# Small tables ahead of x: every large SBUF tile of a two-layer diffusion block starts at a multiple of 2048 bytes

## The chip, the core and the metric

The kernel runs on one core of a Trainium2 chip. The metric is the device time of one execution in microseconds (us), taken as the median of three runs. All tables of weights stream from HBM during the run; activations stay in SBUF, the on-chip memory of 128 partitions, throughout.

## The reference

Two layers over 256 latent and 256 context tokens of width 1024. Each layer is a half-step SwiGLU, a mixer of three parallel branches (pooling, bidirectional gated DeltaNet, attention), and a second half-step SwiGLU, each with a normalization ahead of it that is shifted, scaled and gated from a conditioning vector. In the second layer the context tokens stop after the mixer's keys and states.

```python
D_MODEL, SEQ, CTX_LEN, DEPTH, D_FF = 1024, 256, 256, 2, 2816

def ffn_sublayer(s, m, g_norm, w_in, w_out):
    h = modulate(rmsnorm(s, g_norm), m[0], m[1])
    return s + FFN_RES * m[2] * swiglu(h, w_in, w_out)

def trunk_layer(x, xc, mod, mod_c, p, ctx_out):
    ...
    x = ffn_sublayer(x, mx[0:3], p["norm_ffn1"], p["w_ffn1_in"], p["w_ffn1_out"])
    xc = ffn_sublayer(xc, mc[0:3], p["norm_ffn1"], p["w_ffn1_in"], p["w_ffn1_out"])
    x, xc = mixer_sublayer(x, xc, mx[3:6], mc[3:6], p, ctx_out)
    x = ffn_sublayer(x, mx[6:9], p["norm_ffn2"], p["w_ffn2_in"], p["w_ffn2_out"])
    if ctx_out:
        xc = ffn_sublayer(xc, mc[6:9], p["norm_ffn2"], p["w_ffn2_in"], p["w_ffn2_out"])
    return x, xc
```

## The kernel before

**Products.** All dense products work on tiles of 128 channels by up to 512 tokens (latent 0 to 255, context 256 to 511). To keep more digits than one pass gives, each factor is split into an upper and a lower half (`_hi`, `_lo`, type float32r) and a product of a 128 x 128 block of weights is three matmuls: upper by upper (line 2034), upper weights by lower rows (line 2035), lower weights by upper rows (line 2036). The weights are the stationary operand, loaded ahead of every matmul; the moving operand is one row of `h` (the normalized input) or of `a` (the hidden layer, or what goes into a merge or output product), 512 or 256 elements of 4 bytes in each partition.

```python
def products(out, rows_hi, rows_lo, j, k, i, n, first, last):

    wh, wl = w_hi[:, j % RING, k * P:(k + 1) * P], w_lo[:, j % RING, k * P:(k + 1) * P]
    c = n if isinstance(n, slice) else slice(0, n)
    pe.matmul(out, wh, rows_hi[:, i, c], start=first, stop=False)
    pe.matmul(out, wh, rows_lo[:, i, c], start=False, stop=False)
    return pe.matmul(out, wl, rows_hi[:, i, c], start=False, stop=last)
```

**Weights.** Blocks of up to 8 x 128 columns pass through a ring of four: SyncE's queue loads one into `raw` when TensorE has done with the one four before, ScalarE casts it to `w_hi` (line 824), VectorE subtracts in place, `w_lo` = `raw` - `w_hi` (line 1448), and signals TensorE. `raw` and `w_lo` are the same memory.

**Stages.** In order: SwiGLU of layer 0 (up: 22 pairs of 48 matmuls with `h` moving, then down: 8 output tiles of 66 matmuls with `a` moving, the last of them in two halves of 256 tokens), the mixer of layer 0 (its projections and 24 gate tiles have `h` moving, its merge and output products have `a` moving; the gates fill the time between small dependent matmuls of the DeltaNet), two more SwiGLUs, the mixer of layer 1, and the last SwiGLU. Merge, output and last SwiGLU of layer 1 have the latent tokens alone, 256 columns. One projection of the mixer (lines 2174 to 2176, 24 matmuls a layer) has `h` moving and its own weights `ba_hi` and `ba_lo` stationary. The small matmuls of the DeltaNet, of attention and of pooling take plain float32 operands from tiles of the mixer (`um`, `xm`, `vd_nat`, `y`, `tm`, `amT`, `qkm` and others). Beside the SwiGLUs VectorE also forms the modulation vectors from streamed rows (line 1480).

**Where the tiles lie.** SBUF tiles are given addresses in the order in which they are declared, each from the next multiple of 32 bytes; all partitions have the same layout. A tile that was closed gives its place to the next one. The addresses in the program before, in bytes from the start of a partition, with what is left over a multiple of 2048:

| tiles | first address | mod 2048 | mod 64 |
|---|---|---|---|
| x, h_hi, h_lo, raw and w_lo, w_hi, ada, buf_a, buf_b, rms, inv, consts | 16512 (x) to 118912 (consts) | 128 | 0 |
| masks, c_wide | 120448 | 1664 | 0 |
| small tables (ones, eps_col, ..., scale_first) | 128640 to 130464 | various | 0 or 32 |
| mod_rest, mod, gain | 130528 to 132704 | various | 32 |
| a_hi, a_lo, ada_first; qkvT; ba_raw, ba_hi, ba_lo; k_nat, amT, tm, qkm, q_dec, em, eg, wT, state | 133088 (a_hi), 178144 (a_lo) | 2016 | 32 |
| conv, kT, v_nat, pool_nat, pool_mats, prob, probT | 149536 on | 32 | 32 |
| um, xm, vd_nat, y | 194496 on | 1984 | 0 |

A row of 512 elements has 2048 bytes and a block of weights 512, so all rows of one tile have the same remainder, and the weight blocks one of four.

Of the kernel before, what the change touches and what calls it, by code (L numbers as in the profile page):

```python
# [13 lines left out]
P = 128  # L14
D = 1024
KD = D // P
# [3 lines left out]
DEPTH = 2  # L20
# [36 lines left out]
N_VEC = 131  # L57
# [69 lines left out]
def build_program(nc, a):  # L127
    with ExitStack() as ctx:
        def sb(name, shape, dt=F32, at=ctx):
            return at.enter_context(nc.sbuf_tensor(name, shape, dt))  # L130
# [12 lines left out]
                return self.before[layer] + n  # L143


        x = sb("x", [P, KD, TOK])
        with ExitStack() as s:
            gate_in = sb("gate_in", [P, 4, 3, TOK], at=s)
# [16 lines left out]
        ident_r = masks_r[:, C_IDR - N_KEEP:C_IDR - N_KEEP + P]  # L165
        masks = sb("masks", [P, N_CONST - N_KEEP])
        gate_sums = nc.dram_tensor("gate_sums", (DEPTH, N_GATE, P, TOK), F32, kind="Internal")
        ones = sb("ones", [P, P])
        eps_col = sb("eps_col", [P, 1])
        one_col = sb("one_col", [P, 1])  # L170
        vecs = sb("vecs", [P, DEPTH, N_VEC])
        nfin = sb("nfin", [P, KD])
        c_in = sb("c_in", [P, KD, 2])
        c_act = sb("c_act", [P, KD, 2])
        ada_sum = sb("ada_sum", [P, 4])
        scale_first = sb("scale_first", [P, KD, 2])
        mod_rest = sb("mod_rest", [P, ADA_REST // 2, 4])
        mod = sb("mod", [P, DEPTH, ADA, 2])
        gain = sb("gain", [P, DEPTH, 3, KD, 2])
# [2485 lines left out]
```

## Time and profile before

| what | value |
|---|---|
| runs | 2309.74, 2313.53, 2316.89 us; median 2313.53 |
| profiled execution, span | 2314.8 us, 33776 instructions |
| TensorE busy, matmuls | 2216.4 us (96%), 12654 |
| VectorE, ScalarE, GpSimd busy | 1371.3, 885.8, 218.8 us |
| moved by DMA | 303.86 MB, mean 131 GB/s |
| mean granted TensorE clock | 0.980 |

The profile is of one execution on the only core. Its span runs from the first to the last instruction; what lies around the span is not shown, and the span is 1.3 us over the median of the runs. Matmuls are pipelined: the profile gives a matmul of 512 columns some 390 ns, but the next one begins after some 230, so the rate of a stage is read from the distance between starts and not from the duration.

### The profile page before, as it was taken

The page shows a single profiled execution, that of the slowest core. Times are in us where ns is not written, and L with a number is a line of the kernel's source. Part 1 is how long each engine was busy: PE and PEld are TensorE (multiplying, and loading weights), DVE is VectorE, ACT ScalarE, POOL GpSimd, SP SyncE. Part 2 cuts the span into 40 slices and gives each one's busy share as a digit, 9 for nine tenths or more (in the row PEclk, how much of TensorE's full clock was granted, in tenths as well). Part 3 has the DMA queues.
Part 4 walks back from the last instruction along what each step waited for, and adds up shares of the span by engine and source line. Part 5 has one row for each costly group of instructions (what it writes and reads, how often), then busy time and mean ns, then how long its engine had stood idle before and what let it go on. Part 6 is the DMA issues. An engine that isn't in the chain of part 4 may idle for free.

```text
span 2314.8 us, 33776 instructions
## 1 busy us (share of the span) xinstructions
PE 2216.4 (96%) x12654; PEld 1859.2 (80%) x12654; DVE 1371.3 (59%) x2301; ACT 885.8 (38%) x1375; POOL 218.8 (9%) x287
## 2 busy tenths in 40 slices
PE   6999999999999999999999999999999998898998
PEld 3888878987558777888887888888889777788998
DVE  4778876533456457478875256655256555665554
ACT  3433312533444325342322253332244552355553
POOL 0001112000001200301101100000110001101001
PEclk8999999999999999999999999999999999899999
DMA  6455554422112205345554344444333311144555
GB/s 260 154 190 197 189 180 128 134 82 83 41 41 69 69 28 202 117 164 197 189 189 124 96 127 148 145 140 141 94 127 119 107 51 54 58 162 146 181 174 153
DMA packets 96912, 303.86 MB, mean 131 GB/s; under 512 B 10672, under 2 KB 17328, under 8 KB 95920
## 3 DMA queue, kind: packets, MB, share of 16 engines
q1 hardware_dynamic: 77520, 232.96, 30.9%
q0 software_dynamic: 18720, 69.21, 8.8%
q8 instruction: 68, 1.11, 0.2%
q10 hardware_dynamic: 576, 0.34, 0.0%
q14 instruction: 28, 0.23, 0.0%
HBM read 291.99 MB, written 10.49 MB: 131 GB/s over the span
## 4 chain that ended last, share of the span: by engine, by line
PE 56%; DVE 4%; ACT 2%; DMA 1%; issue 1%; DVEq 0%; ACTq 0%; SPq 0%
PE ps L2034 16%; PE ps L2036 16%; PE ps L2035 16%; DVE w_lo L1448 1%; PE ps L2285 1%; PE ps L2306 1%; PE ps L2400 1%; PE ps L2403 1%; PE ps L2411 1%; PE ps L2470 0%; PE ps L2472 0%; PE ps L2222 0%; PE ps L2294 0%; DMA raw<-in_w_down 0%; ACT w_hi L824 0%
## 5 line engine op out<-in xcount | busy, mean ns | idle before, releaser
L2034 PE MATMUL ps<-h_hi,w_hi 128*128 128x512 f32 (+1 forms) x2176 | 777.4, 357 | 30.5 <-DVE w_lo L1448 13.4
L2036 PE MATMUL ps<-h_hi,w_lo 128*128 128x512 f32 (+1 forms) x2176 | 760.2, 349 | 0.0
L2035 PE MATMUL ps<-h_lo,w_hi 128*128 128x512 f32 (+1 forms) x2176 | 760.1, 349 | 0.0
L1448 DVE TENSOR_TENSOR w_lo<-raw,w_hi 128x1024 fp32r<-128x1024 f32 (+2 forms) x416 | 476.1, 1148 | 468.8 <-ACT w_hi L824 463.4
L824 ACT ACTIVATE w_hi<-raw 128x1024 fp32r<-128x1024 f32 (+2 forms) x416 | 404.7, 975 | 624.1 <-DMA raw<-in_w_down 317.2
L2034 PEld LDWEIGHTS ps<-h_hi,w_hi 128*128 128x128 f32 x2176 | 417.7, 192 | 120.6 <-issue 42.5
L2036 PEld LDWEIGHTS ps<-h_hi,w_lo 128*128 128x128 f32 x2176 | 417.9, 192 | 51.9
L2035 PEld LDWEIGHTS ps<-h_lo,w_hi 128*128 128x128 f32 x2176 | 418.4, 192 | 48.4
L2034 PE MATMUL ps<-a_hi,w_hi 128*128 128x512 f32 (+1 forms) x1050 | 362.1, 345 | 10.6 <-DVE buf_b L1911 4.4
L2036 PE MATMUL ps<-a_hi,w_lo 128*128 128x512 f32 (+1 forms) x1050 | 360.9, 344 | 0.0
L2035 PE MATMUL ps<-a_lo,w_hi 128*128 128x512 f32 (+1 forms) x1050 | 359.3, 342 | 0.0
L1480 DVE CUSTOM_DVE_ANT_0 ps<-ada,c_wide 128x1024 f32<-128x1024 f32 x256 | 319.3, 1247 | 7.7 <-DMA ada<-in_w_ada_t 2.6
L2034 PEld LDWEIGHTS ps<-a_hi,w_hi 128*128 128x128 f32 x1050 | 197.2, 188 | 40.3 <-DVE buf_b L1911 6.5
L2035 PEld LDWEIGHTS ps<-a_lo,w_hi 128*128 128x128 f32 x1050 | 197.3, 188 | 26.6
L2036 PEld LDWEIGHTS ps<-a_hi,w_lo 128*128 128x128 f32 x1050 | 197.7, 188 | 25.4
L722 POOL DMA_DIRECT2D ada<-in_w_ada_t x128 | 67.9, 530 | 799.8 <-DVE ada_sum L1480 792.6
L943 ACT ACTIVATE a_hi<-buf_b 128x512 f32 (+3 forms) x88 | 51.0, 579 | 203.9 <-DVE buf_b L1466 203.9
L1471 DVE TENSOR_TENSOR a_lo<-buf_b,a_hi 128x512 f32 (+3 forms) x88 | 54.7, 622 | 26.2 <-ACT a_hi L943 26.1
L684 POOL TENSOR_TENSOR buf_a<-x 128x512 f32<-128x512 f32 (+1 forms) x34 | 45.4, 1335 | 248.9 <-DVE x L1454 248.6
L1454 DVE SCALAR_TENSOR_TENSOR x<-ps,mod,x 128x256 f32<-128x256 f32 (+1 forms) x68 | 30.4, 479 | 56.6 <-PE ps L2036 56.5
L1466 DVE TENSOR_TENSOR buf_b<-buf_a,ps 128x512 f32<-128x512 f32 (+1 forms) x88 | 54.1, 614 | 9.3 <-PE ps L2036 9.3
L939 ACT ACTIVATE buf_a<-ps 128x512 f32<-128x512 f32 (+1 forms) x88 | 47.2, 537 | 12.5 <-PE ps L2036 12.0
(259 smaller groups left out, 1822.8 us busy)
## 6 DMA issues: line engine op xcount, KB each, us to landing
raw<-in_w_up SPq DMA_DIRECT2D x176, 512.0 KB, 3.8
ada<-in_w_ada_t POOLq DMA_DIRECT2D x128, 512.0 KB, 3.9
raw<-in_w_down SPq DMA_DIRECT2D x64, 384.0 KB, 3.2
raw<-in_w_gate SPq DMA_DIRECT2D x48, 512.0 KB, 3.5
raw<-in_w_down SPq DMA_DIRECT2D x64, 320.0 KB, 2.9
raw<-in_w_proj SPq DMA_DIRECT2D x32, 512.0 KB, 3.3
raw<-in_w_merge SPq DMA_DIRECT2D x16, 512.0 KB, 3.7
raw<-in_w_out SPq DMA_DIRECT2D x16, 512.0 KB, 3.3
```

The lines of the kernel that those rows point to most:

```text
L684: link(pool.tensor_tensor(buf_a[:, 1, 0:n], xk, xk, ALU.mult))
L722: pool.dma_start(ada[:, j, :], a["w_ada_t"][ADA_FIRST - KD + 2 * r + j]).then_inc(s_ada[j], 16)
L824: return act.activation(w_hi[:, j % RING, 0:cols], raw[:, j, 0:cols], ACT.Copy)
L939: act.activation(buf_a[:, j, 0:n], ps[:, 2 * j, 0:n], ACT.Silu).then_inc(s_silu, 1)
L943: act.activation(a_hi[:, q, 0:n], buf_b[:, j, 0:n], ACT.Copy).then_inc(s_ahi, 1)
L1448: vec.tensor_tensor(w_lo[:, j % RING, 0:cols], raw[:, j, 0:cols], w_hi[:, j % RING, 0:cols].bitcast(F32), ALU.subtract).then_inc(s_lo, 1)
L1466: vec.tensor_tensor(buf_b[:, j, 0:n], buf_a[:, j, 0:n], ps[:, 2 * j + 1, 0:n], ALU.mult).then_inc(s_mul, 1)
L1471: vec.tensor_tensor(a_lo[:, q, 0:n], buf_b[:, j, 0:n], a_hi[:, q, 0:n].bitcast(F32), ALU.subtract).then_inc(s_alo, 1)
L1480: vec.tensor_tensor_reduce(ps[:, 6:8, :].rearrange("p b n -> p (b n)"), ada[:, j, :], c_wide[:, i, :], 1.0, 0.0, ALU.mult, ALU.add, ada_su ...
L2034: pe.matmul(out, wh, rows_hi[:, i, c], start=first, stop=False)
L2035: pe.matmul(out, wh, rows_lo[:, i, c], start=False, stop=False)
L2036: return pe.matmul(out, wl, rows_hi[:, i, c], start=False, stop=last)
```

## The change

The nine small tables move from behind the masks to the front of the memory, with a filler of 8 elements behind them. With their rounding they take 512 + 32 + 32 + 1056 + 32 + 64 + 64 + 32 + 64 bytes and the filler 32, together 1920, so `x` begins at 16512 + 1920 = 18432 = 9 x 2048. Everything from `x` to the masks moves up by 1920 bytes: the remainder 128 becomes 0 for `x`, `h`, both weight rings, `ada`, `buf_a`, `buf_b`, `rms`, `inv` and `consts`. All that was declared behind the tables moves up by the filler's 32 bytes: `a_hi`, `a_lo`, `ada_first`, `ba_hi`, `tm` and the others at 2016 go to 0, those at 32 to 64, and `um`, `xm`, `vd_nat` and `y` from 1984 to 2016. No instruction, wait, transfer or order changes.

```diff
+        ones = sb("ones", [P, P])
+        eps_col = sb("eps_col", [P, 1])
+        one_col = sb("one_col", [P, 1])
+        vecs = sb("vecs", [P, DEPTH, N_VEC])
+        nfin = sb("nfin", [P, KD])
+        c_in = sb("c_in", [P, KD, 2])
+        c_act = sb("c_act", [P, KD, 2])
+        ada_sum = sb("ada_sum", [P, 4])
+        scale_first = sb("scale_first", [P, KD, 2])
+        sb("pad_rows", [P, 8])
         x = sb("x", [P, KD, TOK])
...
         gate_sums = nc.dram_tensor("gate_sums", (DEPTH, N_GATE, P, TOK), F32, kind="Internal")
-        ones = sb("ones", [P, P])
-        eps_col = sb("eps_col", [P, 1])
-        one_col = sb("one_col", [P, 1])
-        vecs = sb("vecs", [P, DEPTH, N_VEC])
-        nfin = sb("nfin", [P, KD])
-        c_in = sb("c_in", [P, KD, 2])
-        c_act = sb("c_act", [P, KD, 2])
-        ada_sum = sb("ada_sum", [P, 4])
-        scale_first = sb("scale_first", [P, KD, 2])
         mod_rest = sb("mod_rest", [P, ADA_REST // 2, 4])
```

## Rows read from the trace of the kernel before

**Rows 1.** The page's chain that ended last, shares of the span by engine.
```profile
PE 56%; DVE 4%; ACT 2%; DMA 1%; issue 1%; DVEq 0%; ACTq 0%; SPq 0%
```

**Rows 2.** Matmul groups by form: line, engine, operation, tiles, shapes, count, busy, mean ns.
```profile
L2034 PE MATMUL ps<-h_hi,w_hi 128*128 128x512 f32 x1296 | 514.7, 397 | 6.5 <-DVE h_lo L1356 4.4 <-DVE w_lo L1448 2.0
...
L2034 PE MATMUL ps<-h_hi,w_hi 128*128 128x256 f32 x880 | 262.7, 299 | 24.1 <-DVE w_lo L1448 11.4 <-DVE h_lo L1408 6.0 <-DVE h_lo L1356 4.6
...
L2036 PE MATMUL ps<-a_hi,w_lo 128*128 128x512 f32 x566 | 224.8, 397 | 0.0
...
L2034 PE MATMUL ps<-a_hi,w_hi 128*128 128x256 f32 x484 | 138.4, 286 | 5.1 <-DVE buf_b L1911 2.4 <-DVE a_lo L1914 1.6 <-DVE w_lo L1448 0.3
```

**Rows 3.** Timeline, up stage, h moving: first and last of 46 matmuls (start, duration, us).
```profile
89.68 0.39 PE L2035 MATMUL ps<-h_lo,w_hi 128*128 128x512 f32 x1
...
99.88 0.39 PE L2035 MATMUL ps<-h_lo,w_hi 128*128 128x512 f32 x1
```

**Rows 4.** Timeline, down stage, a moving: first and last of 45 matmuls.
```profile
334.72 0.39 PE L2034 MATMUL ps<-a_hi,w_hi 128*128 128x512 f32 x1
...
344.98 0.40 PE L2036 MATMUL ps<-a_hi,w_lo 128*128 128x512 f32 x1
```

**Rows 5.** Timeline, merge of layer 0, a moving: first and last of 44 matmuls.
```profile
877.82 0.39 PE L2036 MATMUL ps<-a_hi,w_lo 128*128 128x512 f32 x1
...
887.85 0.39 PE L2034 MATMUL ps<-a_hi,w_hi 128*128 128x512 f32 x1
```

**Rows 6.** Timeline, small projection, h moving and ba stationary: first and tenth.
```profile
457.52 0.39 PE L2174 MATMUL ps<-h_hi,ba_hi 128*128 128x512 f32 x1
...
459.62 0.40 PE L2174 MATMUL ps<-h_hi,ba_hi 128*128 128x512 f32 x1
```

**Rows 7.** Timeline, last SwiGLU, 256 columns: h, 85 matmuls, and a, 86 matmuls.
```profile
2219.82 0.28 PE L2034 MATMUL ps<-h_hi,w_hi 128*128 128x256 f32 x1
...
2229.89 0.28 PE L2034 MATMUL ps<-h_hi,w_hi 128*128 128x256 f32 x1
...
2279.75 0.28 PE L2034 MATMUL ps<-a_hi,w_hi 128*128 128x256 f32 x1
...
2289.94 0.29 PE L2035 MATMUL ps<-a_lo,w_hi 128*128 128x256 f32 x1
```

**Rows 8.** Windows: busy us (count) of PE, PEld, DVE, ACT, POOL; granted clock, DMA share, GB/s.
```profile
298.00:330.00 32.00, 28.91 (x123) 22.73 (x122) 24.66 (x40) 5.99 (x8) 5.18 (x7) 1.00 0.57 178
890.00:910.00 20.00, 19.39 (x83) 15.65 (x84) 18.98 (x20) 12.26 (x12) 0.00 (x0) 1.00 0.54 181
1010.00:1200.00 190.00, 190.00 (x840) 157.34 (x839) 157.24 (x235) 58.07 (x72) 19.06 (x37) 1.00 0.56 197
1230.00:1320.00 90.00, 90.00 (x387) 72.39 (x387) 32.09 (x45) 18.19 (x23) 15.86 (x11) 1.00 0.36 100
```

**Rows 9.** Waits of TensorE, us 298 to 427: total, times, longest.
```profile
PE ps L2034 <- DVE w_lo L1448: 3.1, 2, 2.5
```

**Rows 10.** Matmul groups by form: the largest of six on um, xm, vd_nat, y.
```profile
L2411 PE MATMUL ps<-xm,um 128*128 128x128 f32 x192 | 25.3, 281 | 0.0
```

**Rows 11.** Timeline, DeltaNet, float32 matmuls: four groups in sequence.
```profile
1934.84 1.06 PE L2403 MATMUL ps<-tm,amT 128*128 128x128 f32 x8
1935.73 1.04 PE L2400 MATMUL ps<-consts,tm 128*128 128x128 f32 x8
...
1937.50 2.10 PE L2411 MATMUL ps<-xm,um 128*128 128x128 f32 x16
1939.44 1.04 PE L2400 MATMUL ps<-consts,tm 128*128 128x128 f32 x8
```

**Rows 12.** Windows of the start, two of those that DMA fills (columns of rows 8).
```profile
15.00:20.00 5.00, 5.00 (x12) 0.89 (x10) 0.00 (x0) 0.00 (x0) 0.00 (x0) 1.00 1.06 426
...
30.00:35.00 5.00, 5.00 (x25) 5.00 (x25) 4.75 (x9) 0.39 (x1) 0.00 (x0) 0.50 1.02 409
```

**Rows 13.** Window at a stage change, h moving, 256 columns (columns of rows 8).
```profile
432.00:439.00 7.00, 6.40 (x30) 6.40 (x31) 2.58 (x5) 3.34 (x7) 0.00 (x0) 0.53 0.73 250
```

## The prediction, made before the changed kernel was run

> **What bounds the kernel now.** I read the page's busy times first, then its chain, then the matmul groups by form, and last the timeline of single stages. TensorE is busy 96% of the span by the table above and has the only large share of the chain [rows 1], so a change that adds no instruction can only count through the rate of the matmuls or through a wait of TensorE. The groups by form say which matmuls these are [rows 2]: each row stands for one of the three lines of a product, so 512 columns of `h` come 3 x 1296 = 3888 times, 256 columns of `h` 3 x 880 = 2640 times, 512 columns of `a` 3 x 566 = 1698 times, 256 columns of `a` 3 x 484 = 1452 times. The mean durations there are no help, since neighbours overlap; the reader should take the distance between starts.
>
> That distance is the finding. With `h` moving, 45 steps take 99.88 - 89.68 = 10.20 us, 226.7 ns each [rows 3]. With `a` moving, 44 steps take 10.26 us, 233.2 ns [rows 4], and in the merge of layer 0, another stage with other blocks and other neighbours, 43 steps take 10.03 us, 233.3 ns [rows 5]. Shape, weights ring, clock and busy share are alike; the address is not: `h` lies 128 past a multiple of 2048, `a` 2016 past one, that is, half way into 64 bytes. The third case turns the operands round: `h` is moving, but the stationary `ba` lies at 2016, and 9 steps take 2.10 us, 233.3 ns [rows 6]. So one operand at 2016 goes with some 6.6 ns more per matmul of 512 columns, whichever operand it is. With 256 columns nothing of it is left: 84 steps of `h` take 10.07 us and 85 of `a` 10.19 us, 119.9 ns both [rows 7].
>
> **The change, part by part.** Nothing is added or removed; each part is a set of addresses.
>
> (1) `a` goes from 2016 to 0, the weights from 128 to 0. Both are then alike in their remainder, as `h` and the weights are today. Whether the 6.6 ns come from `a` starting inside 64 bytes or from the two operands being differently placed, both reasons are gone. Worth 1698 x 6.6 = 11.2 us, if `a` takes the pace of `h`. I see no row for a start at exactly 0; the nearest are the ones at 128 and at 2016, so 226.7 and 233.3 bound it, and I take 226.7, since a start at 0 is like 128, and unlike 2016, in being a multiple of 128, and the two operands are alike as in rows 3.
>
> Most of this lies on the path. In the second SwiGLU's down stage TensorE is busy in every one of 90 us [rows 8], and the first and third run the same loop. What is late next there is VectorE, which has 32 of these 90 us to do and so is far off; in the up stage it runs beside TensorE at 226.7 ns with 157 of 190 us busy and holds nothing up [rows 8]. Not covered are the first down stage's first 32 us, where TensorE waits 3.1 us for weights that VectorE splits late [rows 9], and 890 to 910 us, where VectorE is busy 18.98 of 20 us with gates and merges [rows 8]. These two windows hold 123 + 83 = 206 matmuls, or 206 x 6.6 = 1.4 us that may turn into waits for VectorE. I take half, 0.7 us.
>
> (2) `ba` goes from 2016 to 0: 48 matmuls x 6.6 = 0.3 us gained, bounds 0 and 0.3.
>
> (3) `h` and the weights go from 128 to 0. The two column counts give the price of a column: (226.7 - 119.9) / 256 = 0.417 ns, so 512 columns alone are 213.6 ns and both counts carry the same 13.1 ns on top. If a start at 128 caused some of that, up to 13.1 x 3888 = 51 us could come off the wide `h` matmuls; and if 0 were as bad as 2016, 6.6 x 3888 = 25.7 us would be added. I take nothing: the on-top is equal for 512 columns, which run over a multiple of 2048 when they start at 128, and for the first 256, which do not; and the weight blocks, of which one in four runs over such a multiple, show no step of their own in the even 226.7 ns [rows 3].
>
> (4) `um`, `xm`, `vd_nat` and `y` go from 1984 to 2016, the other mixer tiles from 2016 to 0 or 32 to 64. The matmuls on those four are six groups, 560 matmuls together, the largest of 192 [rows 10]. The trace has both kinds side by side at one clock: eight of `tm` and `amT`, which lie at 2016, take 1935.73 - 1934.84 = 0.89 us, 111 ns each, and sixteen of `xm` and `um`, at 1984, take 1.94 us, 121 ns with the change of stage in them [rows 11]. The one placed worse is not the slower one. Nothing, then, with bounds of 560 x 6.6 = 3.7 us either way, since more tiles gain that remainder than lose it.
>
> (5) All DMA targets move too. Transfers are hidden except at the start, where 5 to 40 us are filled with them at 426 GB/s at best and 409 later [rows 12]. If the better figure held for the 35 us, 35 x 17 / 426 = 1.4 us would be saved; the same loss is possible. I take nothing.
>
> (6) The stage changes come a few us earlier, and the granted clock may fall in other places. At a mean granted clock of 0.53 one such stretch, at the lower level of 1.2 GHz for most of it, let 30 matmuls through in 6.40 us [rows 13], which at 119.9 ns would take 3.6 us: 2.8 us for one stretch more or less. I take nothing, and 2.8 us for the range.
>
> Sum: -11.2 + 0.7 - 0.3 = -10.8 us. The profiled span of 2314.8 us becomes 2304.0; it stands 1.3 us over the median of the runs, so the median goes from 2313.5 to 2302.7 us, 0.47% less.
>
> **The rivals.** *The address is not the reason.* The 6.6 ns could belong to the stages of `a` by themselves, to the shorter blocks of the down stage for example, and the change would do nothing: 2313.5 us. For it speaks that no row here has `a` at another address. Against it speaks that the merge works on full blocks, and that `h` slows down by the same 6.6 ns beside `ba`, in a stage between two that run at the faster pace [rows 5, 6]. That VectorE takes the gain instead is bounded by the 1.4 us of (1) and leaves the sign alone.
>
> The Trainium skill, SBUF — State Buffer, section Door 1, states that SBUF has 16-byte cachelines and that each access that crosses to a new line pays a penalty. By that rule alone 128, 2016 and 0 are equally good starts, being multiples of 16, and the time would stay at 2313.5 us. The difference between rows 3 and rows 4 does not agree with it as the whole account.
>
> *A start at 0 is better than one at 128.* Then (3) pays: if half of the 13.1 ns on the wide matmuls goes, 3888 x 6.6 = 25.7 us for `h` and another 11.2 for `a`, and the time is 2302.7 - 36.9 = 2265.8 us. Against it stand the equal extras of both column counts.
>
> *A start at 0 is worse than one at 128* (the slower side). Place: every wide matmul whose row and weights both begin at a multiple of 2048. Price: the nearest one that the trace has for a placement, 6.6 ns. On `h` that is 25.7 us, while `a` gains nothing because it keeps its 233.3: 2313.5 + 25.7 = 2339.2 us. With `a` gaining as in (1), it decides as soon as 10.8 / 25.7 = 42% of the `h` matmuls pay it. For it speaks only that no row shows a start at 0; against it that `x`, `h`, weights and buffers already share one remainder, so no two of them become more alike than they are.
>
> **How the numbers follow.** Forecast 2302.7 us: chance 0.73. No effect: 0.12. Better at 0: 0.09. Worse at 0: 0.06. A measurement of this kernel can tell 0.3%, about 6.9 us, from no change; the three runs alone lie 7 us apart. The forecast's own spread is the sum of the small terms, +3.7, +2.8, +1.4 and +0.7 upward and the same downward, seldom all at once: 2297 to 2308. The range reaches from 2296 us to the no-effect case at 2313 us, and leaves the two cases of a start at 0 (0.15) outside. Faster by over 0.3% means under 2306.6 us: nine tenths of the forecast's chance, 0.66, and all of the better-at-0 case, together 0.75. Within 0.3%: 0.07 + 0.12 = 0.19. Slower: 0.06.
>
> **What would show it.** In the changed kernel's timeline, 44 steps of `a` in the first down stage should take 9.98 us instead of 10.26, and 43 steps of the merge 9.75; 45 steps of `h` should still take 10.20 us, nine of `ba` 2.04, and the 256-column steps 119.9 ns. The second down stage's window of 90 us should count some 398 matmuls, not 387. Waits of TensorE on line 1448 in the first down stage may grow from 3.1 to about 4 us. The prediction is wrong if `a` keeps its 233.3 ns, if the pace of `h` moves either way, or if the pace comes as told and the span does not follow.

## The result, and the profile after

The changed kernel takes 2302.17 us (median of six runs, 2300.28 to 2311.86), the kernel before 2315.16 us (six runs, 2309.74 to 2316.89). The ratio is 0.9955, with a 95% interval of 0.9939 to 0.9971. The forecast was 2302.7 us, 10.8 us less; measured are 13.0 us less between the medians, and the interval stands for 6.7 to 14.1 us.

The lines of the changed kernel's file stand one further down: 2035 to 2037 are the three matmuls of a product, 1449 is VectorE's split. The page's chain has the same shares as in [rows 1]:

```profile
PE 56%; DVE 4%; ACT 2%; issue 1%; DMA 1%; DVEq 0%; ACTq 0%; SPq 0%
```

The timeline of TensorE in the changed kernel (start, duration in us, line): first and last of 46 matmuls of the first up stage, of 45 of the first down stage, of 46 of the merge, of the first 23 of the small projection's 24, and of 86 each with `h` and `a` in the last SwiGLU, in this order.

```profile
90.68 0.39 PE L2036 MATMUL ps<-h_lo,w_hi 128*128 128x512 f32 x1
...
100.88 0.39 PE L2036 MATMUL ps<-h_lo,w_hi 128*128 128x512 f32 x1
...
334.84 0.39 PE L2037 MATMUL ps<-a_hi,w_lo 128*128 128x512 f32 x1
...
344.81 0.39 PE L2036 MATMUL ps<-a_lo,w_hi 128*128 128x512 f32 x1
...
879.67 0.39 PE L2037 MATMUL ps<-a_hi,w_lo 128*128 128x512 f32 x1
...
889.88 0.39 PE L2037 MATMUL ps<-a_hi,w_lo 128*128 128x512 f32 x1
...
453.41 0.40 PE L2175 MATMUL ps<-h_hi,ba_hi 128*128 128x512 f32 x1
...
458.42 0.39 PE L2176 MATMUL ps<-h_lo,ba_hi 128*128 128x512 f32 x1
...
2215.77 0.28 PE L2037 MATMUL ps<-h_hi,w_lo 128*128 128x256 f32 x1
...
2225.97 0.28 PE L2035 MATMUL ps<-h_hi,w_hi 128*128 128x256 f32 x1
...
2276.77 0.28 PE L2037 MATMUL ps<-a_hi,w_lo 128*128 128x256 f32 x1
...
2286.97 0.28 PE L2035 MATMUL ps<-a_hi,w_hi 128*128 128x256 f32 x1
```

Steps of `h` are 10.20 / 45 = 226.7 ns, as in [rows 3]. Steps of `a` in the down stage are 9.97 / 44 = 226.6 ns, not the 233.2 of [rows 4]; in the merge 10.21 / 45 = 226.9, not the 233.3 of [rows 5]; beside `ba` 5.01 / 22 = 227.7, not the 233.3 of [rows 6]. With 256 columns both stay at 10.20 / 85 = 120.0 ns, as in [rows 7].

The windows of [rows 8, 12] in the changed kernel (busy us and count of PE, PEld, DVE, ACT, POOL; granted clock, DMA share, GB/s), with one more from 847 to 871 us:

```profile
298.00:330.00 32.00, 29.40 (x129) 23.68 (x128) 24.89 (x41) 6.01 (x8) 5.18 (x7) 1.00 0.60 184
890.00:910.00 20.00, 18.06 (x80) 14.74 (x79) 19.30 (x21) 11.94 (x12) 0.00 (x0) 1.00 0.57 185
1010.00:1200.00 190.00, 190.00 (x840) 157.30 (x839) 157.04 (x236) 58.14 (x72) 19.53 (x37) 1.00 0.57 196
1230.00:1320.00 90.00, 89.72 (x396) 74.35 (x397) 32.97 (x47) 18.67 (x24) 16.10 (x12) 1.00 0.37 105
847.00:871.00 24.00, 24.00 (x83) 14.71 (x83) 7.71 (x22) 2.98 (x5) 0.00 (x0) 0.50 0.04 7
15.00:20.00 5.00, 5.00 (x9) 0.81 (x8) 0.23 (x1) 0.00 (x0) 0.00 (x0) 1.00 1.06 438
30.00:35.00 5.00, 5.00 (x25) 5.00 (x25) 4.75 (x9) 0.04 (x1) 0.00 (x0) 0.50 1.03 423
```

The waits of TensorE from 298 to 427 us (total, times, longest), which answer to [rows 9]:

```profile
PE ps L2035 <- DVE w_lo L1449: 2.9, 3, 1.7
```

The reader should see the count in the second down stage, 396 for 387 in the same 90 us (some 398 were forecast), and the same 840 in the up stage. From the first to the last full-width matmul with `a`, the three down stages and the merge with output took 298.2 to 409.4, 1220.5 to 1328.5, 1593.0 to 1700.6 and 877.2 to 952.6 us before, and 300.6 to 408.3, 1221.5 to 1326.7, 1593.6 to 1698.1 and 879.1 to 952.6 us after: 3.5 + 2.8 + 3.1 + 1.9 = 11.3 us less.

The profiled execution as a whole is only 4.6 us shorter, 2310.2 us for 2314.8. It is the slowest of the six runs, 2311.86 us, and the window from 847 to 871 us shows why: the granted clock was 0.50 for all of it, and 83 matmuls passed, where the kernel before had 126 in the same 24 us at a mean granted clock of 0.86. The stretch of gates and small matmuls around it, 426 matmuls before and 427 after, took 61 us from 816 to 877 before and 67 us from 812 to 879 after. These 6 us go with the clock: 11.3 - 6 is close to the 4.6 us that the span shows. The kernel without its filler, reported below, has the same paces and a granted clock of 1.00 over the whole of this stretch (805 to 867 us there), so the new paces do not by themselves bring such a fall.

### The profile page after: what moved, and what is told of

Read it like the earlier page. It is cut to its first block, busy times and chain, and to the rows that moved or that the text cites. A ratio compares the mean times of both kernels' runs of the same rounds, so it can differ in the third digit from the quotient of the medians.

```text
span 2310.2 us, 33776 instructions
## 1 busy us (share of the span) xinstructions
PE 2213.9 (96%) x12654; PEld 1863.6 (81%) x12654; DVE 1370.2 (59%) x2301; ACT 885.3 (38%) x1375; POOL 218.7 (9%) x287
## 4 chain that ended last, share of the span: by engine, by line
PE 56%; DVE 4%; ACT 2%; issue 1%; DMA 1%; DVEq 0%; ACTq 0%; SPq 0%
PE ps L2035 17%; PE ps L2036 16%; PE ps L2037 16%; DVE w_lo L1449 1%; PE ps L2286 1%; PE ps L2307 1%; PE ps L2401 1%; PE ps L2473 1%; PE ps L2404 1%; PE ps L2471 1%; PE ps L2412 1%; PE ps L2223 0%; PE ps L2295 0%; ACT w_hi L825 0%; DMA raw<-in_w_up 0%
```

## The experiments

The prediction had left two accounts of the 6.6 ns open, since the change removes both. Theory A: an operand that begins half way into 64 bytes costs. Theory B: a difference between the places of the moving and of the stationary operand costs. The rivals were that addresses are not the reason at all, and that a start at 0 itself is better or worse than one at 128. Paces below are means over the steps between starts in a stage (steps over 300 ns, or 160 for 256 columns, left out), taken in the second up stage for `h` and the second down stage for `a`, and for 256 columns in the last SwiGLU, where nothing else is said. "Wide" is 512 columns, "narrow" 256. From the run with `h` 256 bytes further on to the two surveys each kernel ran only once, and single executions of the kernel before lie between 2308.73 and 2324.22 us; there the paces carry the argument, and no time decides anything by itself.

**Only `a` moved.** The tables stay, `h` and weights stay at 128, `a` and `ba` come to 0.

```diff
         gain = sb("gain", [P, DEPTH, 3, KD, 2])
+        sb("pad_a", [P, 8])
```

> The tables stay behind the masks; only a filler of 32 bytes ahead of a, so a and ba go from 2016 to 0 past a multiple of 2048, while x, h and the weights stay at 128. Theory A (a wide matmul loses 6.6 ns when an operand begins half way into 64 bytes): the steps of a fall to 226.7 ns, h stays at 226.7, and the time is that of the whole change, about 2302 us. Theory B (it loses when the moving and the stationary operand have different remainders of 2048): a and the weights still differ, by 128, so a stays at 233.3 ns and the time at 2315 us.

Measured: 2309.41 us, ratio to the kernel before 0.9974 (0.9958 to 0.9990). Its timeline, first and last of 45 matmuls:

```profile
1229.74 0.40 PE L2036 MATMUL ps<-a_lo,w_hi 128*128 128x512 f32 x1
...
1239.96 0.39 PE L2035 MATMUL ps<-a_hi,w_hi 128*128 128x512 f32 x1
```

10.22 / 44 = 232.3 ns: `a` at an exact multiple of 2048 is still slow, so theory A falls, and so does the idea that such a start is good in itself. The small gain fits the wide pace, at most 1698 x 0.9 = 1.5 us (the third SwiGLU stayed at 233.3 ns), and the narrow one, 118.7 for 120.0 ns, at most 1452 x 1.3 = 1.9 us; the rest of the 6 us lies inside the interval.

**Only `x`, `h` and the weights moved.** They come to 0, `a` and `ba` to 1888; the difference between `a` and the weights is 1888, as before.

```diff
+        sb("pad_front", [P, 480])
         x = sb("x", [P, KD, TOK])
```

> A filler of 1920 bytes ahead of x instead of the tables: x, h and the weights go to 0 past a multiple of 2048, a and ba come to 1888, which is again half way into 64 bytes. Theory A: h 226.7 ns, a 233.3 ns, time as before, 2315 us. Theory B: the same paces, since a and the weights differ. A third theory, that the move of h to 0 carries the gain: about 2302 us with a at 233.3 ns.

Measured: 2314.30 us, ratio 0.9995 (0.9977 to 1.0013). `h` 226.7 ns, `a` 233.4, `ba` 234.1, each as in the kernel before, where the same count gives 226.7, 233.4 and 234.1. Every address from `x` on is another, every difference the same, and so is every pace. The third theory, that the move of `h` carries the gain, falls.

**The change without its filler.** Everything lies at 2016, alike and half way into 64 bytes.

```diff
-        sb("pad_rows", [P, 8])
         x = sb("x", [P, KD, TOK])
```

> The change without its filler of 32 bytes: x, h, both weight rings, ada, the buffers and a all lie at 2016 past a multiple of 2048, all alike and all half way into 64 bytes. Theory A: every wide matmul slows down; 233.3 ns for h if one late start costs as much as two, which is 3888 x 6.6 = 25.7 us over the kernel before, about 2341 us; 240 ns and some 2378 us if the two operands' losses add up. Theory B: all remainders are equal, so 226.7 ns everywhere and about 2302 us.

Measured: 2300.22 us, ratio 0.9924 (0.9897 to 0.9950). First and last of 46 matmuls each with `h` and `a`:

```profile
1099.62 0.39 PE L2036 MATMUL ps<-h_hi,w_lo 128*128 128x512 f32 x1
...
1109.82 0.39 PE L2036 MATMUL ps<-h_hi,w_lo 128*128 128x512 f32 x1
...
1229.78 0.39 PE L2034 MATMUL ps<-a_hi,w_hi 128*128 128x512 f32 x1
...
1239.98 0.39 PE L2034 MATMUL ps<-a_hi,w_hi 128*128 128x512 f32 x1
```

Both 10.20 / 45 = 226.7 ns. Not one large tile is at a multiple of 2048 or even of 64, and the whole gain is there. What gains in the change is that `a` and the weights become alike, not that they come to a round number.

**`a` 64 bytes further on than the weights.**

```diff
         gain = sb("gain", [P, DEPTH, 3, KD, 2])
+        sb("pad_a", [P, 16])
```

> The changed kernel with 64 bytes more ahead of a: a and ba lie 64 past a multiple of 2048, h and the weights at 0. Theory A: 64 is as good as 0, a at 226.7 ns, time 2302 us. Theory B: a and the weights differ, a at 233.3 ns, time 2313 us. The same 2313 us if what counts is 128 bytes or more rather than 64.

Measured: 2301.04 us, ratio 0.9925 (0.9900 to 0.9951). By the time alone theory A would have won here. The trace says otherwise: wide `a` at 229.0 ns, wide `h` beside `ba`, which lies 64 further on, at 233.4, and narrow `a` at 117.8 instead of 120.0. What the wide ones lose, 1698 x 2.3 = 3.9 us, the narrow ones nearly give back, 1452 x 2.2 = 3.2 us. `a` lies 64 past its weights, `h` 64 ahead of `ba`: so the difference has a size and a sign, and what it does depends on the number of columns.

**`h` 256 and `a` 192 bytes further on than the weights** (counted modulo 512, the size of a weight block).

```diff
         x = sb("x", [P, KD, TOK])
+        sb("pad_h", [P, 64])
...
+        sb("pad_w", [P, 64])
         with ExitStack() as s:
             raw = sb("raw", [P, RING, KD * P], at=s)
...
         gain = sb("gain", [P, DEPTH, 3, KD, 2])
+        sb("pad_a", [P, 48])
```

> The changed kernel with h 256 bytes and a 192 bytes further on than the weights (differences of 512, the size of a weight block). Theory B (what counts is the difference between moving and stationary operand, least cost at 0): both far from 0, so the wide matmuls of h and a take some 233 ns; 5586 x 6.6 = 37 us over the changed kernel, about 2339 us. Theory C (two reads in step with each other disturb each other, so being half a block apart is best): h falls below 226.7 ns, at best to the 213.6 ns that 512 columns alone take, 3888 x 13.1 = 51 us less, down to about 2251 us.

Measured: 2302.63 us, and neither theory as written. First and last of 46 matmuls with `h` and of 45 with `a`:

```profile
1099.65 0.39 PE L2039 MATMUL ps<-h_lo,w_hi 128*128 128x512 f32 x1
...
1109.86 0.39 PE L2039 MATMUL ps<-h_lo,w_hi 128*128 128x512 f32 x1
...
1229.66 0.40 PE L2038 MATMUL ps<-a_hi,w_hi 128*128 128x512 f32 x1
...
1239.93 0.40 PE L2040 MATMUL ps<-a_hi,w_lo 128*128 128x512 f32 x1
```

`h` at 256 takes 10.21 / 45 = 226.9 ns, as at 0, and `a` at 192 takes 10.27 / 44 = 233.4. The difference counts modulo 256, not 512 or 2048. Narrow `a` fell to 116.7 ns, and to 114.8 in layer 1's merge and output.

**`h` 64 and `a` 96 bytes further on** (as above, with fillers of 16, 112 and 24 elements).

> h 64 bytes and a 96 bytes further on than the weights. Theory B, by difference alone: wide h at the 229.0 ns that a showed at a difference of 64 in the run before, narrow h (256 columns) near 117.8 ns, wide a between the 229.0 ns at 64 and the 232.3 ns at 128; wide matmuls cost 3888 x 2.3 + 1698 x 4 = 16 us, narrow ones give back 2640 x 2.1 + 1452 x 1.5 = 8 us: about 2310 us. Theory A (only starting half way into 64 bytes costs): h at 226.7 ns, a at 233.3 ns, 2313 us.

Measured: 2308.12 us; wide `h` 228.9 and narrow `h` 117.8 ns, as `a` had at 64; wide `a` 233.4, narrow `a` 120.0. At 96 `a` is where the kernel before had it, since 1888 = 7 x 256 + 96, and shows its old pace. Theory B's 229 to 232 for `a` was too low; the time is 2 us under it.

**The weights moved by 32**, so that `h` is at -32 and `a` at +32.

```diff
+        sb("pad_w", [P, 8])
         with ExitStack() as s:
             raw = sb("raw", [P, RING, KD * P], at=s)
...
         w_hi = sb("w_hi", [P, RING, KD * P], F32R)
+        sb("pad_ada", [P, 8])
```

> Both weight rings lie 32 bytes past h and 32 bytes ahead of a, so the difference is -32 for h and +32 for a. Theory B with the sides that the runs before show (64 cost 2.3 ns, -64 cost 6.7 ns): wide h at some 230 to 233 ns, 13 to 26 us lost, wide a at 227 to 229 ns; about 2315 to 2330 us. Theory A: both slow, since the weights begin half way into 64 bytes: 233.3 ns for h and a, about 2339 us.

Measured: 2322.80 us; 233.3 ns for wide `h` and for wide `a`, narrow `h` 118.3, narrow `a` 116.7. It lies within theory B's span of times, but its lower pace for `a` was wrong: at +32 there is no cheap side. By itself this run would have suited A's paces, though not its 2339 us.

**`h` 16 and `a` 256 bytes further on.**

```diff
-        h_hi = sb("h_hi", [P, KD, TOK], F32R)
-        h_lo = sb("h_lo", [P, KD, TOK], F32R)
+        h_hi = sb("h_hi", [P, KD * TOK + P], F32R)
+        h_lo = sb("h_lo", [P, KD * TOK + P], F32R)
+        h_hi, h_lo = (t[:, 4:4 + KD * TOK].rearrange("p (k n) -> p k n", k=KD) for t in (h_hi, h_lo))
...
         gain = sb("gain", [P, DEPTH, 3, KD, 2])
+        sb("pad_a", [P, 64])
```

> h begins 16 bytes, a 256 bytes further on than the weights. Theory B: wide h near 227 ns, wide a near 233 ns, 11 us over the changed kernel, about 2313 us. Theory C: a falls below 226.7 ns, at best to 213.6 ns: 2302 - 1698 x 13.1 = 2280 us.

Measured: 2313.12 us, the forecast figure, but by another way. First and last of 45 matmuls with `h` and of 45 with `a`:

```profile
1099.75 0.40 PE L2039 MATMUL ps<-h_hi,w_lo 128*128 128x512 f32 x1
...
1109.94 0.40 PE L2038 MATMUL ps<-h_lo,w_hi 128*128 128x512 f32 x1
...
1239.82 0.39 PE L2039 MATMUL ps<-a_hi,w_lo 128*128 128x512 f32 x1
...
1249.79 0.39 PE L2038 MATMUL ps<-a_lo,w_hi 128*128 128x512 f32 x1
```

`a` at 256 takes 9.97 / 44 = 226.6 ns (226.8 over the stage, the period of 256 again), while `h` pays at 16 already, 10.19 / 44 = 231.6 (231.7 over the stage). 3888 x 5.0 = 19 us are the price of that by count, and 11 us over the changed kernel is what one run shows: narrow `h`, 118.7 ns in the last SwiGLU and 116.9 to 118.7 in the other stages, gives back some 5 us; the rest of the gap was not followed up. That this time met its forecast is luck.

**A difference for each stage, twice.** The slots of the ring get 64 elements more, and load, cast, split and products take their columns from `w_at[0]` on, which each engine's program sets ahead of a stage:

```diff
+W_AT = (4, 12, 20, 2, 16, 12)
...
-            raw = sb("raw", [P, RING, KD * P], at=s)
+            raw = sb("raw", [P, RING, KD * P + 64], at=s)
...
-                sp.dma_start(raw[:, j, 0:cols], src).then_inc(s_raw[j], 16)
+                sp.dma_start(raw[:, j, w_at[0]:w_at[0] + cols], src).then_inc(s_raw[j], 16)
...
-                wh, wl = w_hi[:, j % RING, k * P:(k + 1) * P], w_lo[:, j % RING, k * P:(k + 1) * P]
+                cw = slice(w_at[0] + k * P, w_at[0] + (k + 1) * P)
+                wh, wl = w_hi[:, j % RING, cw], w_lo[:, j % RING, cw]
```

> The ring slots are 256 bytes longer, and within its slot a block of weights lies further on by a number of bytes of its own in each stage, so that moving minus stationary, modulo 256, is 240, 208, 176, 248, 192, 208 in the six stages (first SwiGLU, first mixer, second, third SwiGLU, second mixer, last SwiGLU). Theory B, in the form that the runs so far leave it in (only the difference modulo 256 counts; 512 columns are best at 0 and take 549 to 562 cycles at every other multiple of 16; 256 columns are best near 192 with 278 cycles): wide matmuls at 229 to 234 ns in the first four stages, some 5586 x 6 = 33 us lost, narrow ones of the last two stages at 116 to 118 ns, some 2900 x 3 = 9 us gained on the changed kernel: about 2326 us. A rival: the single dip at 64 (229.0 ns) is one of several, and one of 240, 208, 176 or 248 gives less than 226.7 ns.

> The same with differences 48, 80, 112, 144, 240, 176 in the six stages. Theory B: 229 to 234 ns for wide matmuls in the first four stages, about 2326 us. The rival: one of 48, 80, 112, 144 is below 226.7 ns.

Measured: 2322.72 and 2328.48 us. With the runs before they give wide paces for all multiples of 16, from the stage named:

| difference mod 256 | wide ns | from |
|---|---|---|
| 0 | 226.7 | `h` and `a`, changed kernel; `h` at 256 |
| 16, 32, 48 | 231.7, 233.3, 231.9 | `h`; `a`; `h`, first SwiGLU |
| 64, 80 | 229.0, 230.1 | `a`; `a`, first mixer |
| 96 | 233.4 | `a`, kernel before |
| 112 | 233.3 and 227.2 | `h` and `a` of one run |
| 128 | 232.4 | `a` moved alone |
| 144, 160, 176 | 233.3, 234.1, 232.0 | `h`, third SwiGLU; beside `ba`, before; `h` |
| 192, 208, 224 | 233.3, 233.1, 233.3 | `a`; `h`, first mixer; `h` |
| 240, 248 | 233.2, 230.7 | `h`, first SwiGLU; `h`, third SwiGLU |

None is below 226.7 ns, so the rival of these two runs falls, and the change has chosen the best of the tried differences for wide matmuls. Off 0 the difference does not fix the pace alone: at 112 `h` and `a` of the same SwiGLU differ by 6 ns, as the first and last of 44 matmuls with `h` and of 46 with `a` show:

```profile
1099.76 0.40 PE L2061 MATMUL ps<-h_lo,w_hi 128*128 128x512 f32 x1
...
1109.79 0.39 PE L2062 MATMUL ps<-h_hi,w_lo 128*128 128x512 f32 x1
...
1249.73 0.39 PE L2061 MATMUL ps<-a_lo,w_hi 128*128 128x512 f32 x1
...
1259.93 0.39 PE L2061 MATMUL ps<-a_lo,w_hi 128*128 128x512 f32 x1
```

What else sets it there was not found.

**A version that beats both kernels.** Layer 1's mixer and last SwiGLU have nearly only narrow matmuls, and these were quicker off 0. First the weights 64 bytes further on there, a difference of 192, with 0 in the other stages:

```diff
+W_AT = (0, 0, 0, 0, 16, 16)
```

> The changed kernel with difference 0 in the first four stages, and in layer 1's mixer and last SwiGLU, where nearly all matmuls have 256 columns, the weights 64 bytes further on than h and a: a difference of 192 modulo 256. Theory B: wide matmuls keep 226.7 ns, narrow ones in these two stages go from 119.9 to 115.7 ns. Some 1056 + 528 + 384 of them run without a pause, 1968 x 4.2 = 8 us, and some 950 beside the DeltaNet's small matmuls may give up to 4 us more: 2290 to 2294 us, 0.35 to 0.5% under the changed kernel. The rival: the 115.7 ns of a narrow a in the run with a at 192 belonged to a's own place, and h stays at 119.9 ns: about 2299 us.

Then 248 instead of 192 in the last SwiGLU (`W_AT = (0, 0, 0, 0, 16, 2)`):

> As the run before, but in the last SwiGLU the weights lie 8 bytes further on than h and a (difference 248) instead of 64 (192). In the survey narrow a showed 115.8 ns at 248 in the third SwiGLU's halves; in the run before narrow h and a took 117.5 and 117.8 ns at 192 in the last SwiGLU, more than the 115.7 expected. If the pace belongs to the difference: 1584 x 1.9 = 3 us less than the run before, about 2291.5 us. If narrow matmuls settle by other things too, as the run before hints: 116 to 120 ns, 2291 to 2298 us.

Measured: 2294.68 us, ratio to the kernel before 0.9913 (0.9891 to 0.9935), and 2294.76 us, ratio 0.9903 (0.9886 to 0.9920). Both intervals lie under the changed kernel's 0.9939 to 0.9971. They overlap with 0.9897 to 0.9950 of the run without the filler, which has the changed kernel's paces; but all twelve executions of the two versions, 2288.17 to 2297.41 us, lie under the lowest of that run, 2297.70, and of the changed kernel, 2300.28. In the first four stages the difference is 0, and wide matmuls keep 226.7 ns although the longer slots now start 256 bytes apart modulo 2048. Windows of the last SwiGLU, up and down, in the changed kernel, in the first and in the second version (columns as above):

```profile
2110.00:2230.00 120.00, 117.91 (x978) 117.31 (x978) 66.40 (x85) 70.33 (x96) 0.00 (x0) 1.00 0.54 175
2240.00:2290.00 50.00, 50.00 (x418) 49.90 (x417) 26.45 (x31) 19.75 (x25) 9.69 (x11) 1.00 0.66 182
```

```profile
2100.00:2220.00 120.00, 118.00 (x999) 117.41 (x999) 67.02 (x86) 70.11 (x97) 0.00 (x0) 1.00 0.54 180
2230.00:2280.00 50.00, 50.00 (x427) 50.00 (x426) 28.28 (x33) 20.49 (x26) 9.68 (x11) 1.00 0.65 187
```

```profile
2100.00:2220.00 120.00, 117.95 (x1008) 117.36 (x1008) 68.64 (x88) 72.56 (x100) 0.00 (x0) 0.99 0.52 179
2230.00:2280.00 50.00, 49.85 (x431) 49.65 (x431) 28.23 (x33) 20.64 (x27) 9.70 (x11) 1.00 0.66 189
```

978, 999 and 1008 matmuls pass in the same 120 us. At 192 narrow `h` takes 117.5 and `a` 117.8 ns, not the 115.7 expected, so the first version ends just above its forecast; at 248 they take 115.6 and 115.7 ns, as expected, worth 1584 x 2.0 = 3.2 us, which the two medians, 0.1 us apart with runs 8 us apart, can't show.

## Why the prediction was right

**The bound and the finding** held: no instruction changed, and the distance between starts carried the result. The reading of rows 3 to 6, that the 6.6 ns belong to addresses, was right; what the address must do was left open there. The words "half way into 64 bytes", given first, were the wrong one of the two accounts. The run without the filler shows it: everything at 2016, half way into 64 bytes, and `h` and `a` at 226.7 ns. The forecast held whichever of the two was true, so its hit says nothing about the mechanism; the experiments do. That the time came within 0.5 us of the forecast is in part luck: the kernel before took 2315.16 us for the 2313.5 that the forecast set out from, and the gain was 13.0 us for 10.8.

**(1)** The pace of `a` came out at 226.6 to 226.9 ns for the 226.7 taken, and 1698 x 6.6 = 11.2 us stands beside 11.3 us read from the four stages. The bounds 226.7 and 233.3 were taken from placements, and the ground given, that 0 is a multiple of 128, was no ground; `a` moved alone to 0 kept 232.4. The other one given, that the two operands are alike as in rows 3, is what the runs bear out. The 0.7 us set aside for VectorE was too much: the wait on its split in the first down stage is 2.9 us for 3.1, not 4, and of the merge's 312 x 6.6 = 2.1 us 1.9 arrived, although TensorE's idle time from 890 to 910 us rose from 0.6 to 1.9 us.

**(2)** `ba` fell to 227.7 ns, 48 x 5.6 = 0.3 us, as said. **(3)** `h` kept 226.7 ns and 120.0 ns at 0, and the run with only `h` and weights moved kept its time. Both rivals of a start at 0 fall with it, since only a difference counts and that of `h` and weights stayed 0.

**(4)** The small matmuls did not change their pace. Two groups in sequence in the changed kernel's timeline:

```profile
1933.24 1.06 PE L2404 MATMUL ps<-tm,amT 128*128 128x128 f32 x8
1934.14 1.04 PE L2401 MATMUL ps<-consts,tm 128*128 128x128 f32 x8
...
1935.90 2.10 PE L2412 MATMUL ps<-xm,um 128*128 128x128 f32 x16
1937.85 1.04 PE L2401 MATMUL ps<-consts,tm 128*128 128x128 f32 x8
```

0.90 us for eight and 1.95 for sixteen, 0.89 and 1.94 in [rows 11]. **(5)** The start moved 438 and 423 GB/s in the windows that had 426 and 409 [rows 12]. The kernel without filler, with all targets half way into 64 bytes, had 412 GB/s from 10 to 35 us, as the kernel before, and the changed kernel 421; the others had 413 to 422. With one execution each for a term of a microsecond, this stays open.

**(6)** The term was mis-sized: 2.8 us were allowed for a stretch of half the clock [rows 13], and the one from 847 to 871 us cost some 6 us. The profiled run has a mean granted clock of 0.975, the other five 0.979 to 0.982; the median did not feel it, the profiled span did.

Of the rivals, *the address is not the reason* falls with the run without the filler and the one with `a` alone, which differ in addresses only. The Trainium skill's rule on 16-byte cachelines (SBUF — State Buffer, section Door 1) is no account of the 6.6 ns: starts at 0, 16, 32, 64 and 96 past the weights are all multiples of 16 and gave 226.7, 231.7, 233.3, 229.0 and 233.4 ns.

What in the chip makes it so was not tried. The runs show that the pace depends on where the moving row lies against the weight block, modulo 256 bytes, and off 0 on something more. That weights are loaded while the matmul before them streams (TensorE's weight loads are busy 81% of the changed kernel's span, its matmuls 96%) makes two reads that meet a likely cause, but this is argued, not shown.

The Trainium skill, SBUF — State Buffer, section "A bandwidth-pool intuition that's wrong", states that TensorE has a second, independent read port for weight loads. The paces above, 226.7 to 234.1 ns as the distance between the two operands' addresses changes, speak against the two reads being wholly independent; where they would meet, no run here shows.

## What to carry to other kernels

When a matmul's pace differs between two stages of like shape, compare the addresses of its moving and its stationary operand, and first of all their difference modulo 256 bytes; a filler of a few bytes was worth half a per cent of this matmul-bound kernel, and a round address by itself nothing. Read the pace from the starts in the timeline: the run with `a` at 64 had the right time by the wrong theory, because wide and narrow matmuls moved in opposite ways. The best difference depends on the number of columns, so stages of unlike width may each want their own.

## What the hardware showed that was not expected

Of the addresses only the difference was seen to count, with a period of 256 bytes: 226.7 ns at 0, 226.7 and 226.8 at 256, 231.7 ns at 16. Narrow matmuls turn it round: 120.0 ns at 0 is among their slowest, 115.6 at 248, 116.7 at 32, 117.8 at 64. And off 0 stages settle at more than one pace for the same difference, 233.3 and 227.2 ns at 112 for wide matmuls, 115.1 and 117.8 ns for narrow `a` at 64 in the first and the second SwiGLU, so a table like the one above holds for its stages and not beyond.
